# One 1 MB transfer for a quad of weights, in place of two of 512 KB, in the last two products of an encoder layer

**Profiler page.** One profiled execution on the slowest core, in us unless ns is written; L12 is line 12 of the kernel. 1 busy time (PEld: TensorE's weight loads), 2 busy tenths in 40 slices (PEclk: granted clock), 3 DMA queues, 4 the chain that ended last, 5 costly groups with the idle time before them and its releaser, 6 DMA issues.

```text
span 1640.5 us, 21587 instructions
## 1 busy us (share of the span) xinstructions
PE 1626.4 (99%) x7512; PEld 1353.6 (83%) x7512; DVE 1346.5 (82%) x1678; ACT 972.4 (59%) x1378; POOL 28.7 (2%) x27
## 2 busy tenths in 40 slices
PE   9999999999999999999999999999999999999998
PEld 7888888888888888888888888888888888888887
DVE  6778867869787777968777779989889978989898
ACT  6654556556655565655555656656566756566664
POOL 1010000000000000000000000000000000000000
PEclk9999999999999999999999999999999999999999
DMA  8766665656546564655655567767666575767664
GB/s 307 220 184 188 199 212 153 207 148 211 167 145 202 161 208 142 218 156 163 195 162 173 166 200 250 245 205 245 208 229 216 197 252 180 260 197 240 226 212 161
DMA packets 134382, 328.52 MB, mean 200 GB/s; under 512 B 10656, under 2 KB 15264, under 8 KB 134304
## 3 DMA queue, kind: packets, MB, share of 16 engines
q1 hardware_dynamic: 133168, 326.93, 62.7%
q10 hardware_dynamic: 1136, 0.57, 0.1%
HBM read 319.08 MB, written 8.39 MB: 200 GB/s over the span
## 4 chain that ended last, share of the span: by engine, by line
PE 97%; DVE 1%; ACT 1%; issue 0%; DMA 0%; ACTq 0%; SPq 0%
PE bank L2316 13%; PE bank L2318 13%; PE bank L2319 13%; PE bank L2211 12%; PE bank L2213 12%; PE bank L2214 12%; PE bank L2008 3%; PE bank L2009 3%; PE bank L2010 3%; PE bank L2082 2%; PE bank L2083 2%; PE bank L2084 2%; PE bank L2063 1%; PE bank L2145 1%; DVE w_lo L1376 1%; ACT w_hi L785 1%
## 5 line engine op out<-in xcount | busy, mean ns | idle before, releaser
L2316 PE MATMUL bank<-w_lo,aT_hi 128*128 128x512 f32 x668 | 260.7, 390 | 0.3 <-DVE arena L1588 0.3
L2319 PE MATMUL bank<-w_hi,aT_lo 128*128 128x512 f32 x668 | 260.0, 389 | 0.0
L2318 PE MATMUL bank<-w_hi,aT_hi 128*128 128x512 f32 x668 | 259.9, 389 | 0.0
L2211 PE MATMUL bank<-w_lo,aT_hi 128*128 128x512 f32 x588 | 231.1, 393 | 0.0
L2214 PE MATMUL bank<-w_hi,aT_lo 128*128 128x512 f32 x588 | 229.2, 390 | 0.0
L2213 PE MATMUL bank<-w_hi,aT_hi 128*128 128x512 f32 x588 | 229.0, 389 | 0.0
L906 ACT ACTIVATE w_hi<-raw 128x1024 fp32r<-128x1024 f32 (+1 forms) x126 | 132.6, 1058 | 149.9 <-PE bank L2319 133.3
L1376 DVE TENSOR_TENSOR w_lo<-raw,w_hi 128x1024 fp32r<-128x1024 f32 x119 | 145.3, 1221 | 76.0 <-ACT w_hi L785 76.0
L1689 DVE TENSOR_TENSOR w_lo<-raw,w_hi 128x1024 fp32r<-128x1024 f32 (+1 forms) x126 | 152.6, 1217 | 37.9 <-ACT w_hi L906 37.6
L785 ACT ACTIVATE w_hi<-raw 128x1024 fp32r<-128x1024 f32 x119 | 125.3, 1054 | 59.2 <-PE bank L2214 56.5
L2316 PEld LDWEIGHTS bank<-w_lo,aT_hi 128*128 128x128 f32 x668 | 125.5, 188 | 27.2 <-DVE w_lo L1689 0.8
(11 more groups left out here) (428 smaller groups left out, 3398.8 us busy)
## 6 DMA issues: line engine op xcount, KB each, us to landing
raw<-in_w_in_dram SPq DMA_DIRECT2D x262, 512.0 KB, 3.9
raw<-in_w_out_dram SPq DMA_DIRECT2D x100, 512.0 KB, 4.3
raw<-in_w_gate_dram SPq DMA_DIRECT2D x90, 512.0 KB, 4.8
stage<-in_w_in_dram SPq DMA_DIRECT2D x56, 512.0 KB, 3.7
stage<-in_w_gate_dram SPq DMA_DIRECT2D x38, 512.0 KB, 4.9
stage<-in_w_out_dram SPq DMA_DIRECT2D x28, 512.0 KB, 4.9
out_dram<-arena SPq DMA_DIRECT2D x7, 1024.0 KB, 6.1
arena<-in_x_dram SPq DMA_DIRECT2D x4, 1024.0 KB, 7.3
```

Source lines behind the costliest of these rows:

```text
L2211: nc.tensor.matmul(ps, ahi, wlo, start=touched[k] == 0, stop=False)
L2316: nc.tensor.matmul(ps, ahi, wlo, start=touched[k] == 0, stop=False)
L2318: nc.tensor.matmul(ps, ahi, whi, start=False, stop=False)
L2319: return nc.tensor.matmul(ps, alo, whi, start=False, stop=touched[k] == total[k])
```

**Starting point.**

| what | value |
|---|---|
| time, median of 3 runs | 1642.12 us (1641.74 to 1642.25) |
| span of the profiled execution | 1640.5 us |
| TensorE busy (PE) | 1626.4 us, 99% |
| VectorE busy (DVE) | 1346.5 us, 82% |
| ScalarE busy (ACT) | 972.4 us, 59% |
| PE, share of the chain that ended last | 97% |
| stretch 1260 to 1440 us: PE / DVE / ACT busy | 180.00 / 156.56 / 110.25 us |
| same stretch: granted TensorE clock, DMA share, rate | 1.00, 0.67, 225 GB/s |

**Reference program.**

```python
def windowed_gqa(h, w_in, q_g, k_g, sink, w_out):
    u = h @ w_in                      # 4096 x 10240
    q, k, v, z = jnp.split(u, [Q_W, Q_W + KV_W, Q_W + 2 * KV_W], axis=-1)
    ...
    return (o * jax.nn.silu(z)) @ w_out        # 4096 x 4096

def per_layer_embed(x, p_i, norm_g, w_gate, w_proj):
    gate = jax.nn.sigmoid((rms_norm(x, norm_g) @ w_gate).astype(jnp.float32))
    return x + (p_i @ w_proj) * gate.astype(x.dtype)

def reference(...):                   # DEPTH = 1
    h = rms_norm(x, norm_g[0])
    x = x + windowed_gqa(h, attn_w_in[0], ..., attn_w_out[0])
    return per_layer_embed(x, p[0], ple_norm_g[0], ple_w_gate[0], ple_w_proj[0])
```

**Change tried.** Quads whose two halves have the same rows-by-columns shape are loaded by one transfer into the set, once both halves of the set are free; its landing is counted on the semaphore of the first half, and both halves wait for that count. Quads with columns apart (the first two of the first pair of OUT, and the last two of the last pair of GATE) are loaded in two halves as before.

```diff
-    raw_count: int = 0
+    raw_count: tuple = ()
...
+    @property
+    def apart(self):
+        return self.by_tile or (self.stage, self.pair) == (OUT, 0) and self.pos < 2
+
+    def landed(self, h):
+        k = self.raw + h if self.apart else self.raw
+        return k, self.raw_count[k - self.raw]
...
-            raw_count[q.raw + h] += 1
-        q.raw_count = 16 * raw_count[q.raw]
+            raw_count[q.raw + h] += q.apart or h == 0
+        q.raw_count = tuple(16 * raw_count[q.raw + h] for h in range(2))
...
+                if not q.apart:
+                    sp.wait_ge(lo_done, max(q.raw_free))
+                    src = w[2 * q.i * P:2 * (q.i + 1) * P, q.pair * 2 * N:(q.pair + 1) * 2 * N]
+                    sp.dma_start(raw_set(q.raw), src.rearrange("(h q) n -> q h n", q=P)).then_inc(raw_in[q.raw], 16)
+                    return
                 for h in range(2):
                     sp.wait_ge(lo_done, q.raw_free[h])
...
             def hi_unit(q, h):
 
                 if h < 2:
-                    act.wait_ge(raw_in[q.raw + h], q.raw_count)
+                    landed, count = q.landed(h)
+                    act.wait_ge(raw_in[landed], count)
...
             def weight_sums_1(q):
 
                 for h in range(2):
-                    dve.wait_ge(raw_in[q.raw + h], q.raw_count)
+                    landed, count = q.landed(h)
+                    dve.wait_ge(raw_in[landed], count)
```

**After the run.** New time over old: 1.0049, so close to no change.

The kernel after the change took 1650.66 us, median of four runs (1647.16 to 1653.49), beside 1642.18 us for the kernel before (1641.74 to 1642.54). The ratio is 1.0049, with a 95% interval of 1.0036 to 1.0062: slower by half a per cent, 8.5 us by the medians.

A forecast was written before the change was run, and what follows sets the result against it. The prediction took TensorE to bound the last two products; 1642.1 us plus some 1.5 us lost at the starts of the column pairs gave 1643.6 us, range 1641.3 to 1651.0 us.

The forecast's parts named there:

- likeliest case: Whole kernel: a time within 0.2% of the kernel before, chance 0.62.
- What bounds the kernel: Last two products: TensorE, busy 99% of the span, sets the time, so fewer DMA issues win nothing.
- The mechanism: In merged quads, the first half comes 2.5 + 2.5 = 5 us later, holding ScalarE about 2 us.
- the steady alternation: Dense and seven-product quads taking turns; halves issued 2.5 us apart, the set's next use about 10 us after 1401.65.
- the usual quad: Typical quad in the last two products: costs nothing, as TensorE comes about 4 us after a split unit is ready.
- the step that placed and sized the loss: Starts of the column pairs: ScalarE's extra 2 us can use up the reserve, some 1.5 us in all.
- the reserve: ScalarE's lead over TensorE in splitting weights, about 4 us; at pair starts ScalarE already waited up to 3.1 us.
- The danger that it named: Every pair start, seven in number, loses 1 to 2 us, giving 1652 us; slower by over 0.2% had chance 0.34.
- The strongest way to the other side: Fewer transfers in flight land weights sooner, giving back at most 1 to 2 us, 1640.5 us; faster by over 0.2%: 0.04.

**Why the prediction was wrong in its likeliest case and right in its range.**

The forecast was 1643.6 us, with the best chance for a change of less than 0.2%; measured were 1650.66 us, 0.49% more than the kernel before.

The main cause of the slowdown is one dense quad. The ninth quad of the first column pair of OUT (the product with `w_out`) refills the buffer set of the quad right before it. When it comes in one transfer, its first half can no longer be loaded while VectorE still works through the old second half. TensorE then waited 2.93 us and ran 3.4 us at half clock, 4.8 us of the 7.0 us that the profiled execution lost where the change acts. With that quad alone put back into halves the whole loss shrank from 1.0049 to 1.0009 times the kernel before; with that quad alone made whole the kernel before became 1.0027 times as long.

What bounds the kernel: right. The prediction held that TensorE sets the time and that fewer issues on the DMA queue win nothing. With the fifty seven-product quads in whole megabytes and all dense ones in halves, the time was 1642.75 us beside 1643.34 us, a ratio of 0.9998 (0.9989 to 1.0008).

The mechanism: right. It said that a first half must now wait for the other half of its set, and that ScalarE would be held. ScalarE's waits for weights in the last two products grew from 22.1 us (9.0 + 7.3 + 5.8) to 122.6 us. The two parts of the delay were sized badly against each other. The prediction added 2.5 us for a megabyte's landing, from the 7.3 us that a megabyte of x took; megabytes of weights landed in 5.0 to 5.3 us at the median, and at the quad that mattered 4.95 us against 3.93. It took 2.5 us for the distance of the two issues, from one place in the steady alternation; at that quad it was 3.6 us, because VectorE had three other operations (979.03 to 981.5 us) between the two halves. The sum, 5 us predicted and 4.6 us measured there, came out close only because the two errors nearly cancel. With two half transfers issued only when both halves of the set were free, TensorE waited 2.05 us there instead of 2.93 and the kernel took 1.0022 times the kernel before: most of that wait comes from the late issue, about 1 us from the size. Of the whole loss the late issue alone gives less than half, since with it neither the half clock nor the waits in GATE came.

That the usual quad costs nothing: nearly right. With only the ninth quad put back, ScalarE still waited 123.2 us for weights, while the time was 1.0009 times that of the kernel before, and TensorE lost 1.4 us in GATE (the product with `w_gate`).

Where it failed: the step that placed and sized the loss, that ScalarE's extra delay would use up the reserve only at the starts of the column pairs, for some 1.5 us in all. The loss was some 8 us, and most of it lay in the middle of the first pair. The prediction worked out the reserve for one dense quad in the steady alternation, about 4 us, and asked for exceptions only at pair starts, where it put the longest wait of the gate rows, 3.1 us. Those rows do not say where a wait lies; the timeline of the kernel before has this one at the eighth quad of a pair, and none of the five at a pair's first quads:

```profile
1316.45 1.06 ACT L906 ACTIVATE w_hi<-raw 128x1024 fp32r<-128x1024 f32 x1 [3.07 <-DMA raw<-in_w_gate_dram]
```

It did not ask of the plan of buffer sets where a quad reloads the set of the quad just before it. At the ninth quad of OUT's first pair the low part was ready only 1.6 us before TensorE came to it; ScalarE's wait of 3.65 us for weights at this very quad in the kernel before was the sign of it. It also left out what a stop of TensorE can bring after it: 1.7 us more from the half clock, in the profiled execution.

The danger that it named, 1 to 2 us at each of seven pair starts, did not come about. In OUT ScalarE waited 6.0 to 6.2 us for weights at the third quad of each later pair, and TensorE lost nothing there (no shift from 991 to 1300 us of the kernel before). The first of these waits:

```profile
1037.64 1.06 ACT L920 ACTIVATE w_hi<-raw 128x1024 fp32r<-128x1024 f32 x1 [6.09 <-DMA raw<-in_w_out_dram]
```

The 2.2 us in GATE, 1309 to 1551 us, are waits of under 1 us each, of TensorE or its weight loads. They lie within the pairs, at the sixth quad of the first, and at the last two quads of the second and of the third; at the fifteenth quad of the second ScalarE had waited 4.1 us for weights. They do not appear when the dense quads are in halves, whether issued early or late, and two of the three places remain when only the ninth quad of OUT is put back. So the megabyte's later landing has a part in them; which quad gives which part was not tried.

That the measured time lies in the range is in part luck. The upper end of 1651.0 us stood for losses at pair starts, which did not occur, and the danger that it was to cover, named as 1652 us, comes to 1649 to 1656 us as seven times 1 to 2 us; two of the four executions, at 1651.41 and 1653.49 us, were above it.

The strongest way to the other side, that fewer transfers let weights land sooner, did not happen: at the median the halves of gate weights landed in 4.8 us, the megabyte in 5.1 us. The Trainium skill, DMA: Bandwidth & Descriptors, section Rules for kernel authors, advises at least 1 MiB in a transfer for the highest bandwidth, and also to issue a transfer early and wait for it late. The traces agree with the first, by little: two halves of gate weights issued 0.37 us apart had both landed after 5.5 us, one megabyte after 5.1 to 5.3 us. They show as well that the first advice is no gain where it breaks the second.

**What to carry to other kernels.**

Before two loads into a buffer are merged into one, look for the consumer with the fewest steps between the release of that buffer and its next use, not at the typical one: the merged load starts when the last part is released. Merge only where that distance is long; here merging the fifty quads with four or more units between was neither loss nor gain, and merging one quad with none between cost about 4 us. With the dense quads of GATE merged, which have two to eight units between, the profiled executions lost another 1.4 and 2.2 us in all. Many waits on a helping engine (some 100 us more of them here) say little by themselves; the few that reach the bounding engine are what costs.

**What was not expected of the hardware.**

In the profiled executions with a wait of 2.93 or 3.08 us on a TensorE that had run without a gap, the granted clock fell from 2.4 to 1.2 GHz for 3.4 us, beginning 0.9 to 1.7 us behind the wait. With a wait of 2.05 us at the same place it stayed at 2.4 GHz. It probably does not follow each such wait: with the ninth quad alone made whole, the mean clock was 1.000 in five of the eight runs and 0.996 to 0.998 in three, and the longest run, 1650.44 us, was the one at 0.996. That those five had the same wait is not shown, since only one of the eight was profiled; their times, 1645.5 to 1647.8 us, are all above the longest of the kernel before, 1644.68 us. The spread of the kernel after, 6.3 us in four runs, fits such falls (mean clocks of 0.999, 0.998, 0.998 and 0.996, in the order of the times); the kernel before spread over 2.7 us in 29 runs. The Trainium skill, TensorE: Matmul & The Clock Gate, section HAM oscillation — how this bites in real kernels, describes that a wait for a transfer can let the engine fall back to the slow clock so that the work after it starts slowly; the trace agrees, with matmuls of 0.63 us for 0.39 us from 0.9 us behind the wait on.

A transfer of twice the size landed only 0.3 us later at the median (5.1 against 4.8 us for gate weights), but the halves of the kernel before mostly shared the engines with each other. At the quad that mattered it landed 1.0 us later (4.95 against 3.93 us).
